# A hybrid attention and convolution layer: opening on 512 tokens with six resident products, the gate by stationary w_ada, and the relative bias added by VectorE

### Which function is being tuned?

```python
c_act = jax.nn.silu(c)
mod = (c_act @ w_ada[l] + b_ada[l])[:, None, :]          # 2048 -> 3 x 2048
shift, scale, gate = jnp.split(mod, 3, axis=-1)
h = x * (1.0 + scale) + shift
proj = h @ w_in[l]                                       # 2048 -> 5632
q, k, v, g_attn, glu_a, glu_b, g_conv = jnp.split(proj, SPLIT_POINTS, axis=-1)
y_attn = banded_sink_attention(q, k, v, rel_bias, sinks[l]) * jax.nn.silu(g_attn)
y_conv = conformer_conv(glu_a, glu_b, ...) * jax.nn.silu(g_conv)
y = jnp.concatenate([y_attn, y_conv], axis=-1) @ w_out[l]
x = layer_norm(ALPHA * x + gate * y, ln_g[l], ln_b[l])
```

### What was edited?

The opening reads x only up to token 640 of 1152 and accumulates six products of 512 tokens (both halves of GLU rows 0 and 1, and both K chunks) instead of four; three weight slabs stay resident. x of the last 512 tokens is loaded behind the opening, and its four GLU products run as one burst. Convolution rows 0 and 1 run as chains of 512 tokens. The gate is made with w_ada as the stationary operand, two columns moving, summed by VectorE and spread over the partitions through DRAM. VectorE adds the relative bias in fp32 from PSUM into SBUF (SB) ahead of the maximum, and TensorE's two bias products go. The first half of the output product is placed between the halves of the pointwise product. The order of the slabs and the estimates of the scheduler change.

```diff
-NXP = 3
+NXS = 6
+NRES = 3
+TG0 = HALO + 512
-SLABS = [("G", 0), ("K", 0), ("G", 1), ("M", 0), ("Q", 0), ("M", 1), ("Q", 1), ("G", 2), ("V", 0), ("Q", 2), ("G", 3),
-         ("A", 0), ("M", 2), ("Q", 3), ("G", 4), ("M", 3), ("A", 1), ("M", 4), ("G", 5), ("A", 2), ("M", 5), ("G", 6),
-         ("A", 3), ("M", 6), ("G", 7), ("M", 7), ("C", 0), ("C", 1), ("C", 2), ("C", 3)]
+SLABS = [("G", 0), ("G", 1), ("K", 0), ("Q", 0), ("M", 0), ("Q", 1), ("M", 1), ("G", 2), ("G", 3), ("M", 2),
+         ("A", 0), ("G", 4), ("V", 0), ("Q", 2), ("Q", 3), ("A", 1), ("G", 5), ("M", 3), ("G", 6), ("M", 4),
+         ("A", 2), ("M", 5), ("A", 3), ("M", 6), ("G", 7), ("M", 7), ("C", 0), ("C", 1), ("C", 2), ("C", 3)]
-CHAINS = [(r, 2) for r in range(6)] + [(6, 0), (7, 0), (6, 1), (7, 1)]
+CHAINS = [(0, 0), (1, 0), (0, 1), (1, 1)] + [(r, 2) for r in range(2, 6)] + [(6, 0), (7, 0), (6, 1), (7, 1)]
+FIRST = [("Ga", 0, 0), ("Gb", 0, 0), ("Ga", 1, 0), ("Gb", 1, 0), ("K", 0, 0, 0), ("K", 0, 1, 0)]
+SECOND = [("Gs", 0), ("Gs", 1), ("K", 0, 0, 2), ("K", 0, 1, 2)]
+BURST = [("Ga", 0, 1), ("Gb", 0, 1), ("Ga", 1, 1), ("Gb", 1, 1)]
+THIRD = [("K", 0, 0, 1), ("K", 0, 1, 1)]
...
# GpSimd, the DMA queue
             for p in range(3, 8):
                 ada_load(2 * p - 1)
+                if p in (5, 6, 7):
+                    resident_load(p - 5)
                 ada_load(2 * p)
                 x_load(p)
             ada_load(15)
+            for n in range(8, 16):
+                x_load(n)
...
# TensorE, the opening: loop over j
+                if j == 11:
+                    e.wait_ge(d_res[0], 16)
+                    e.wait_ge(s_ebv, 1)
+                    for kc in range(10):
+                        e.wait_ge(s_h, kc + 1)
+                        first_products(kc, (0,))
+                if j == 13:
+                    e.wait_ge(d_res[1], 16)
+                    for kc in range(12):
+                        first_products(kc, (1,))
+                if j == 15:
+                    e.wait_ge(d_res[2], 16)
+                    for kc in range(14):
+                        first_products(kc, (2,))
+                if j >= 11:
                     kc = j - 1
                     e.wait_ge(s_h, kc + 1)
+                    first_products(kc, (0,) if j < 13 else (0, 1) if j < 15 else (0, 1, 2))
...
# TensorE, the gate
                     if typ == "M":
-                        group(A(psf, bk, [[1, 256]], 0, 2), [(chl[:, kc, :], w[:, kc, :]) for kc in range(KC)]
-                              ).then_inc(s_unit, 1)
+                        for half in range(2):
+                            ins = group(psf[:, bk + half * 2:bk + half * 2 + 2],
+                                        [(w[:, kc, half * 128:(half + 1) * 128], chl[:, kc, :]) for kc in range(KC)])
+                        ins.then_inc(s_unit, 1)
...
# TensorE, the scores
-                        e.wait_ge(s_P32, 4 * i)
+                        e.wait_ge(s_sb, i)
                     e.wait_ge(s_aev, q_ready[g])
-                    for bt, first in ((bhi, True), (blo, False)):
-                        for pr in range(2):
-                            e.matmul(A(psf, S_BANK + pr * 512, [[256, 2], [1, KW]]), lhsT=identb[:, :],
-                                     rhs=A(bt, g * KW, [[0, 2], [1, KW]]), start=first, stop=False,
-                                     skip_group_check=True)
...
# TensorE, the output product
+                elif kind == "WO":
+                    e.wait_ge(s_yc, 8)
+                    e.wait_ge(s_vb2, 1)
+                    e.wait_ge(d_wo, 16 * KC)
+                    wout_half(0)
             e.wait_ge(s_yc, 16)
-            e.wait_ge(s_tn, 16)
-            e.wait_ge(d_wo, 16 * KC)
+            e.wait_ge(s_vb2, 2)
+            for n in range(1, 16):
+                wout_half(n)
...
# VectorE
+                elif kind == "mred":
+                    n = row[1]
+                    e.wait_ge(s_unit, unit[("M", n)] + 1)
+                    e.tensor_reduce(out=gateT[:, 2 * n:2 * n + 2], in_=A(psf, bank(("pe", ("M", n))), [[2, 2], [1, 2]]),
+                                    axis=AX.X, op=ALU.add).then_inc(s_dev, 1)
...
+                elif kind == "SB":
+                    i = row[1]
+                    g, b = ITERS[i]
+                    e.wait_ge(s_S, i + 1)
...
+                    e.tensor_tensor(out=P32[i % 2][:, :, :], in0=A(psf, S_BANK, [[256, 4], [1, KW]]),
+                                    in1=A(bias32, g * KW, [[0, 4], [1, KW]]), op=ALU.add).then_inc(s_sb, 1)
                 elif kind == "MX":
                     i = row[1]
-                    e.wait_ge(s_S, i + 1)
+                    e.wait_ge(s_sb, i + 1)
                     if i >= 2:
                         e.wait_ge(s_nm4, i - 1)
-                    e.tensor_reduce(out=mx[:, i % 2, :], in_=A(psf, S_BANK, [[256, 4], [1, KW]]), axis=AX.X, op=ALU.max
+                    e.tensor_reduce(out=mx[:, i % 2, :], in_=P32[i % 2][:, :, :], axis=AX.X, op=ALU.max
                                     ).then_inc(s_mx, 1)
```

More of the change, by code:

```diff
@@ L72, in stage_order @@
     clock = dict(pe=0.0, act=0.0, dve=0.0)
-    units = [u for s_ in SLABS for u in units_of(s_)]
-    g_units = [u for u in units if u[0] in ("Gb", "Gs")]
+    units = FIRST + SECOND + BURST + THIRD + [u for s_ in SLABS[NRES:] for u in units_of(s_)]
+    g_units = [("Gb", 0, 0), ("Gb", 1, 0)] + [u for u in units[6:] if u[0] in ("Gb", "Gs")]
     todo = dict(pe=[("pe", u) for u in units], act=[], dve=[])
@@ L78, in stage_order @@
     state = dict(table="silu")
+    left = {si: len(units_of(s_)) for si, s_ in enumerate(SLABS)}
+    slab_of = {u: si for si, s_ in enumerate(SLABS) for u in units_of(s_)}
+    for si in range(NRES, NRES + NWB):
+        fin[("load", si)], where[("load", si)] = X_US + SLAB_US * (si - NRES + 1) + 2.0, "dma"
     def evac_of(u):
+        if u[0] == "M":
+            return ("mred", u[1])
         return ("glu",) + u[1:] if u[0] in ("Ga", "Gb") else (("gsb", u[1]) if u[0] == "Gs" else ("act", u))
@@ L89, in next_bank @@
     def next_bank(row):
+        if row[0] == "pe" and row[1] in BANKS:
+            return BANKS[row[1]]
         size = 3 if row[0] == "PW" or row[1][0] == "C" else 4
@@ L98, in needs @@
         if k == "pe":
-            return []
+            return [("load", slab_of[row[1]])] if slab_of[row[1]] >= NRES else []
         if k == "act":
@@ L159, in ready @@
             prev = ring["last"].get(next_bank(row))
+            if prev == ("pe", BURST[0]) and row[1] in BURST:
+                prev = None
             if prev is not None:
@@ L227, in stage_order @@
             ring["bank"][row] = bk
-            ring["next"] = bk + 1
+            ring["next"] = bk + 1 if row[1] not in BANKS else 0
         clock[eng] = start + us
@@ L231, in stage_order @@
         where[row] = eng
+        if row[0] == "pe":
+            si = slab_of[row[1]]
+            left[si] -= 1
+            if left[si] == 0 and NRES <= si < len(SLABS) - NWB:
+                fin[("load", si + NWB)] = max(clock[eng] + 2.0, fin[("load", si + NWB - 1)]) + SLAB_US
+                where[("load", si + NWB)] = "dma"
+        if row == ("pe", units[-1]):
+            fin[("late",)], where[("late",)] = clock[eng] + 26.0, "dma"
         order[eng].append(row)
@@ L340, in build @@
     wg0 = sb("wg0", [128, KC, 256], BF16, o_g0)
-    grow = sb("grow", [3, D], F32, o_g0)
     gate_bc = sb("gate_bc", [128, D], F32, o_g0)
-    xst = [sb("xst%d" % i, [128, 2, TT], F32, o_sgc + i * 9216) for i in range(NXP)]
+    wres = [wg0] + [sb("wres%d" % i, [128, KC, 256], BF16, o_ya + i * 8192) for i in range(2)]
+    xst = [sb("xst%d" % i, [128, 2, TG0], F32, o_sgc + i * 2 * TG0 * 4) for i in range(NXS)]
     Eb = sb("Eb", [16, LB], F32, o_P)
-    bias32 = sb("bias32", [128, 4, KW], F32, o_sig)
-    bias32b = sb("bias32b", [128, 4, KW], F32, o_P + 1024)
     zT = sb("zT", [128, 8, 2, 1024], BF16, o_vT)
@@ L391, in build @@
     assert order["pe"].index(bank3_last) < first_tg1
-    loads = [(fin[("pe", units_of(SLABS[si - NWB])[-1])] if si > NWB else -1.0, 0, "slab", si)
-             for si in range(1, len(SLABS))]
+    loads = [(fin[("pe", units_of(SLABS[si - NWB])[-1])] if si >= NWB + NRES else -1.0, 0, "slab", si)
+             for si in range(NRES, len(SLABS))]
     loads += [(fin[("PV", 31)], 1, "wpw", half) for half in range(2)]
@@ L400, in build @@
     loads.sort()
-    slot_last = {(NADA + si - 1) % NWB: last_unit[si] for si in range(len(SLABS) - NWB, len(SLABS))}
+    slot_last = {(NADA + si - NRES) % NWB: last_unit[si] for si in range(len(SLABS) - NWB, len(SLABS))}
     def bank(row):
@@ L406, in conv_done, with x_wait @@
     def conv_done(c, part):
-        return max(n for (r, j, p), n in conv_no.items() if r == c and p in (2, part))
+        return max(n for (r, j, p), n in conv_no.items() if r == c and (part == 2 or p in (2, part)))
+    def x_wait(e, n):
+        e.wait_ge(d_x[n % NXS], 16 * (n // NXS + 1))
     def pieces(u):
@@ L414, in sem @@
```

(94 more changed lines are left out.)

211 lines of the change are left out of this document (96 added, 115 removed).

### What does the profiler show before the change?

The page is one execution under the profiler, slowest core; times in us unless marked ns, Lnnn a source line. Parts: engine busy times, 40 slices in busy tenths (PEclk is TensorE's granted clock), DMA queues, the critical chain, the costliest instruction groups (busy, mean ns, idle before and its releaser), DMA issues.

```text
span 747.8 us, 11135 instructions; the slowest of 8 cores (743.1 to 747.8 us)
## 1 busy us (share of the span) xinstructions
PE 579.9 (78%) x3693; PEld 293.5 (39%) x3754; DVE 507.7 (68%) x711; ACT 289.4 (39%) x673; POOL 51.2 (7%) x88
## 2 busy tenths in 40 slices
PE   0122332289999999999999989998994879999991
PEld 0011111144544744455455555553441334444440
DVE  4000001059999998996899999999988732776774
ACT  0111111130215751397669768771666310311211
POOL 5100010000000000000000000020001000000000
PEclk9999999999999999999999999999997879999996
DMA  8999999973672333651663513669968602433421
GB/s 150 181 208 205 204 204 202 201 127 57 114 120 50 58 57 64 105 81 35 113 114 57 78 37 58 113 97 170 170 126 170 115 1 114 152 151 148 168 99 71
DMA packets 14842, 88.70 MB, mean 119 GB/s; under 512 B 2081, under 2 KB 3265, under 8 KB 5313
## 3 DMA queue, kind: packets, MB, share of 16 engines
q0 software_dynamic: 11664, 76.58, 54.1%
q1 hardware_dynamic: 3122, 11.41, 4.6%
HBM read 137.95 MB, written 8.78 MB: 196 GB/s over the span
## 4 chain that ended last, share of the span: by engine, by line
PE 46%; DMA 21%; DVE 15%; issue 11%; ACT 4%; DVEq 1%; ACTq 0%; POOLq 0%; POOL 0%
PE psf L550 40%; DMA wb<-wada 18%; DVE vT L929 9%; DMA wb<-wslabs 3%; DVE mx L937 2%; PE psf L630 1%; PE psf L664 1%; ACT zT L843 1%; ACT P L787 1%; PE psb L651 1%; PE psf L639 1%; PE psf L691 1%; DVE tnorm L1000 1%; DVE uT L913 0%; DVE tnorm L994 0%
## 5 line engine op out<-in xcount | busy, mean ns | idle before, releaser
L929 DVE SCALAR_TENSOR_TENSOR vT<-uT,cpk,vT 128x1024 f32<-128x1024 f32 (+1 forms) x300 | 310.4, 1067 | 15.9 <-ACT vT L775 4.4
L550 PE MATMUL psf<-hT,wb 128*128 128x512 bf16 (+2 forms) x1495 | 292.6, 349 | 6.4 <-DMA wb<-wslabs 3.1
L550 PEld LDWEIGHTS psf<-hT,wb 128*128 128x128 bf16 x1536 | 132.7, 99 | 152.8 <-issue 11.9
L550 PE MATMUL psf<-chl,wb 128*128 128x2 bf16 x512 | 15.9, 165 | 99.9 <-DMA wb<-wada 99.9
L881 DVE COPY mtmp<-psf 128x2 f32<-128x2 f32 x16 | 2.5, 159 | 127.4 <-PE psf L550 127.4
L730 ACT ACTIVATE hT<-xst,modT,s1T 128x1152 bf16<-128x1152 f32 x16 | 21.6, 1347 | 120.2 <-DVE s1T L886 62.5
L550 PE MATMUL psf<-woutb,yTa 128*128 128x512 bf16 x252 | 60.1, 379 | 1.5 <-DVE sgcT L1009 1.3
L550 PE MATMUL psf<-woutb,sgcT 128*128 128x512 bf16 x250 | 60.0, 379 | 0.3
L851 ACT ACTIVATE sq<-r,nmean 128x2048 f32<-128x2048 f32 x8 | 16.1, 2008 | 114.2 <-DVE nmean L1034 114.2
L550 PEld LDWEIGHTS psf<-chl,wb 128*128 128x128 bf16 x512 | 15.0, 104 | 112.7 <-issue 112.7
L787 ACT ACTIVATE P<-psf,nm 128x160 f32<-128x160 f32 x128 | 48.7, 393 | 16.3 <-DVE nm L946 16.1
(11 more groups left out here) (101 smaller groups left out, 565.5 us busy)
## 6 DMA issues: line engine op xcount, KB each, us to landing
wb<-wada POOLq DMA_DIRECT2D x24, 1024.0 KB, 20.7
wb<-wslabs POOLq DMA_DIRECT2D x21, 1024.0 KB, 10.2
xst<-xT POOLq DMA_DIRECT2D x8, 1152.0 KB, 23.6
woutb<-wout POOLq DMA_DIRECT2D x16, 512.0 KB, 12.2
xt<-xs SPq DMA_DIRECT2D x8, 1024.0 KB, 4.8
out<-o POOLq DMA_DIRECT2D x8, 1024.0 KB, 4.1
wpwb<-wpw POOLq DMA_DIRECT2D x2, 1024.0 KB, 26.5
wg<-wslabs POOLq DMA_DIRECT2D x1, 1024.0 KB, 22.6
```

The lines of the kernel that those rows point to most:

```text
L550: ins = e.matmul(out, lhsT=l, rhs=r, start=(i == 0), stop=(i == len(pairs) - 1))
L929: e.scalar_tensor_tensor(out=acc[:, lo:lo + n], in0=ub[:, 2 + j + lo:2 + j + lo + n], scalar=cpk[:, C_CW + r * 31 + j:C_CW + r * 31 + j + ...
```

### What were the times without the change?

| what | value |
|---|---|
| time, median of 3 (range) | 749.41 us (747.62 to 750.61) |
| the profiled execution's own time | 749.35 us |
| its span on the slowest core | 747.8 us (cores 743.1 to 747.8) |
| TensorE busy | 579.9 us (78%) |
| VectorE busy | 507.7 us (68%) |
| ScalarE busy | 289.4 us (39%) |
| GpSimd busy | 51.2 us (7%) |
| moved by DMA | 88.70 MB |
| chain that ended last, by engine | PE 46%, DMA 21%, DVE 15%, issue 11%, ACT 4% |

### What was predicted before the run?

The prediction took TensorE and VectorE together to bound the middle, about 160 to 557 us, and DMA the opening. Its terms, +31 -15 -6 -7 -7, gave about -4 us: 745 us predicted, range 731 to 761.

### Did it help?

Slower: a run takes 2.9% more time than it did.

The changed kernel takes 770.9 us (median; 770.5 to 772.0 us) where the kernel before takes 749.4 us: the ratio is 1.029, with a 95% interval of 1.026 to 1.033. It is slower by about 22 us. In some executions of these kernels the cores of a die ran at a lower clock and took longer, and the times and ratios here leave these out (with them the two medians are 771.5 and 750.0 us).

The account below looks back on a forecast made before the run.

Parts of the forecast that it names:

- 24 us net: Attention steps on VectorE: 32 bias additions at about 819 ns, 26 us, less some 2 us from the maximum.
- 31 us more work on VectorE: Middle of the kernel: additions, halved taps and gate sums put 31 us more on VectorE, idle there for only some 30.
- The 2 us that the maximum was to give back: Attention steps: the maximum on VectorE gets some 2 us cheaper because it then reads SBUF.
- 15 us back from interleaved taps: Convolution on VectorE: with more rows ready together, perhaps 120 taps gain 0.1 to 0.19 us each, 15 us.
- The waits of the addition: Middle of the kernel: dependent waits keep the rest of VectorE's idle time; no wait was charged to the additions.
- First taps 6 us sooner: End of the opening: first convolution taps start some 6 us sooner, as half a row is enough for them.
- One output half into TensorE's wait, 7 us: Behind the taps: one output half (32 matmuls) moves into TensorE's wait between the two pointwise halves, 7 us gained.
- 7 us from normalisation hidden behind the last taps: End of the convolution: normalisation of the first half hides behind the last taps, some 7 us gained.
- The other side, 761 us: Taps stay at 1.28 us, every addition brings a further dependent wait, VectorE ends later: about 761 us; slower had chance 0.33.
- taps in halves +5: Convolution on VectorE: taps of two rows in halves cost some 5 us more.
- gate sums +2: Gate: its sums, moved to VectorE, cost 2 us more there.

### Why was the prediction wrong?

The prediction was 745 us, a small gain; the kernel took 770.9, where the kernel before takes 749.4. The main cause of the measured slowdown is the bias addition on VectorE. With the bias put back on TensorE and all else as changed (the order of instructions follows the durations), the kernel took 734.9 us: the addition costs 36 us, and everything else in the change gains 13. With the addition VectorE, and not TensorE, holds up the pointwise stage: it was busy 99.5 of the 100 us from 500 to 600, while TensorE stood idle for most of the time from 530 to 600 us (busy 4.3 us of the last 50).

Two steps of the prediction failed, and together they are the 26 us by which it missed. It charged an addition with little more than its own time, 24 us net, where the stretch from the first tap to the end of the pointwise stage is 34.5 us longer with the additions than with the bias back on TensorE: 26.1 of work and 8.4 of waiting. And it let the first tap come 6 us sooner, where it came 9.7 us later. Point by point, as the prediction put them:

- **31 us more work on VectorE.** Right. 32 additions of 821 ns are 26.3 us, the taps in halves 4.0 and the gate sums 1.2; counted once where instructions overlap, the engine's busy time in that stretch rose by 25.4 us. The 2 us that the maximum was to give back did not come: 819 ns from PSUM, 819 ns from SBUF. The Trainium skill ("VectorE: DVE Perf Modes", "The perf-mode tier table") has `tensor_reduce` and fp32 `tensor_tensor` in the same tier, 1×, in either memory; the trace agrees for the maximum, with 819 ns from each.
- **15 us back from interleaved taps.** Right. Before, 94 of 113 full taps behind a full tap started about 1.38 us after it; in the changed kernel all 42 started about 1.20 us after it. At 0.19 us each, that is some 17 us, an estimate from these spacings. The mean time of a tap, from which the prediction argued, cannot show it: 1282 ns before and 1280 ns after.
- **The waits of the addition.** This is the first failed step: the prediction added no wait to the addition's own time and let dependent waits merely keep the idle time that was there. VectorE's idle time before taps fell by 12.5 us, but all its idle time in the stretch by 5.8 us only, so 6.7 us of new waiting stand elsewhere. With the bias back on TensorE, all its idle time fell by 14.2 us. Most of the difference is in the attention steps: from 310 to 485 us VectorE was idle 19.1 us with the addition and 10.1 without.
- **First taps 6 us sooner.** The second failed step, wrong by 16 us: the first tap came 9.7 us later. The prediction saw that the catch-up product for K runs after the last w_ada slab, and did not carry it on to VectorE: the 28 matmuls stand ahead of the last steps of the GLU products, and took 8.7 us at a granted clock of 0.70. With K behind the GLU and halo products the first tap came 11.2 us earlier, the last tap 9.8 us earlier and the pointwise stage ended 6.3 us earlier, as that kernel's order puts the last LayerNorm sums behind an output half. The late start is worth 6 to 10 us, not the main part.
- **One output half into TensorE's wait, 7 us.** Right. With the half put back behind the pointwise stage the kernel took 778.2 us, 7 us more.
- **7 us from normalisation hidden behind the last taps.** Not shown as a term of its own. The first half of it did move in among the taps. VectorE's idle time between the last tap and the end of the pointwise stage was 22.2 us before, 17.7 in the changed kernel and 21.9 with the bias back.
- **The other side, 761 us.** Half of its mechanism was right (a further wait with each addition), the other half was not (the taps did come closer together), and its size was 10 us too small, because it kept the earlier first tap.

With the bias back, that stretch was 14.9 us shorter than before; the prediction's terms for it without the addition (taps in halves +5, gate sums +2, interleaving -15, normalisation -7) give -15. That the sum fits so well is partly luck, as the taps gave more than forecast and normalisation is not seen by itself.

With measured terms the changed kernel's sum closes: 25.4 us of work, 9.7 us of later first tap, less 5.8 us of idle time, less 6.9 us for the output half give 22.4 us; the spans differ by 22.7.

One thing stays open. The addition cost 20 us in the kernel before (one execution) and 36 us in the changed one. The fixed order of instructions differs between all of these kernels. In the kernel before, the order that came with the addition also left 59 instead of 94 full taps at the longer spacing, some 6 us at 0.19 us each by the same estimate; how much of the rest is the order and how much the waits of the attention step was not separated.

### What carries over to other kernels?

When two engines are both busy for about nine tenths of a stretch, a move of work from one to the other can pay only if the receiver is not the one whose last instruction the next stage needs: here the two bias products taken off TensorE (28 us) gained nothing, and the additions that replaced them on VectorE (26 us) cost 36 us in the changed kernel and 20 us in the kernel before. Judge such a move by adding up the receiver's busy and idle time from its first to its last instruction in the stretch, not by the sender's relief, and charge a new step in a dependent chain with its waits as well as its own time. Whether instructions come closer together shows in their starts and in the idle time before them, not in their mean time. And follow a piece of work that is put into an opening through to the first instruction of the bound engine: what comes ahead of its inputs on any engine delays it, the small halo product included.

### What was not expected of the hardware?

- The maximum over 640 fp32 elements took 819 ns from PSUM and 819 ns from SBUF on VectorE, so reading from SBUF gave nothing.
- Bursts of matmuls in the opening began slowly. The 28 catch-up matmuls, ahead of which TensorE had mostly waited for w_ada slabs, took 8.72 us at a granted clock of 0.70, a mean of its two levels, 1.2 and 2.4 GHz: the first dozen start 0.43 us apart and the others 0.22 us. At the 0.216 us of the output product, all 28 would have been 6.0 us, so 2.7 us went to the clock. The Trainium skill ("TensorE: Matmul & The Clock Gate", "What's actually happening") tells of two levels, 1.2 and 2.4 GHz, of which the idle engine has the lower; the trace agrees for the window from 550 to 600 us, where TensorE was busy 4.3 us and the granted clock was 0.50.
- The kernel before, whose products are spread over the opening, was no faster there, although its row shows a granted clock of 1.00 from 0 to 150 us. Four matmuls took 1.87 us at 124.55 us of that kernel (first line); four of the same size took 1.03 us in the changed kernel, in a stretch with a granted clock of 1.00 (second line). No change of the clock is recorded in that kernel ahead of 160.8 us, so the 1.00 does not tell its clock in the opening.

```profile
124.55 1.87 PE L579 MATMUL psf<-hT,wg 128*128 128x512 bf16 x4
159.81 1.03 PE L613 MATMUL psf<-hT,wres 128*128 128x512 bf16 x4
```

- After TensorE's nearly idle stretch from 530 us on, the first 40 pointwise matmuls took 11.33 us, 0.28 us each. The kernel before lost as much there (11.70 us for 40), so this is no part of the difference.
